# A branch product in three rounded passes, output products 512 columns wide, and the residual's load moved behind `w_out`

## The chip, the cores and the metric

One core of one Trainium2 chip runs the program once per measurement. The metric is device time in microseconds (us), lower is better. TensorE is called PE in the rows, VectorE DVE, ScalarE ACT, GpSimd POOL and SyncE SP.

## The reference, cut to what matters

Two blocks follow each other on 256 tokens of width 1024, all in float32. The first is a hybrid mixer with a residual and a layer norm, then a mixture of 32 experts (top 4), again with residual and norm. The change lies in the end of the mixer:

```python
merged = jax.nn.sigmoid(gate_sb) * (o_sb @ w_branch_sb) + jax.nn.sigmoid(gate_hg) * (o_hg @ w_branch_hgrn)
mix = merged @ w_out
h = layer_norm(ALPHA * x + mix, ln1_g, ln1_b)
logits = h @ router_w + router_b          # top 4 of 32 experts for each token
ffn = moe(h, ...)                         # w_up 1024x2048 and w_down 1024x1024 of each expert
h = layer_norm(ALPHA * h + ffn, ln2_g, ln2_b)
```

`w_branch_sb` and `w_branch_hgrn` are 512x1024, `w_out` is 1024x1024. The second block (attention, convolution, MLP) follows and is not touched.

## The kernel before

The program is cut into blocks of code, each with one stream per engine and a barrier between blocks: `first_mix`, `branches`, `experts`, `second_mix`, `output`. Within a block the order on each engine is the order of the source lines, and semaphores tie the engines together.

A float32 product is computed in one of two ways. Either the matmul reads float32 operands directly, or each operand is split into a rounded high part (ACT copies it to type fp32r, `high_half`) and the rest (DVE subtracts, `low_half`), and three matmuls of fp32r operands are added up: high by high, high by low, low by high (`PASSES`). The weights are split in halves of 1024 columns per partition; the table `SPLITS` numbers these halves, and `whi1`/`wlo1` are rings of four such halves. `high_half(n)` waits until half n-4 has been used (`half_used`), `low_half(n)` for the high part (`w_high1`), PE for the low part (`w_low1`).

In `branches` (line 887) PE computes four branch chunks into PSUM: chunks 0 and 1 (the first branch, `k.osbT` by `w_branch_sb`) with float32 operands through `feature_major`, chunks 2 and 3 (the second branch, `k.hgT`) in three passes. DVE multiplies chunks 0 and 1 into the gates, then per half of the merged vector multiplies chunk 2 or 3 and adds (`merged`), and ACT and DVE split the result into `ms` (the `x_hi` and `x_lo` of the rows; `rest` counts `x_low`). Then come the products with `w_out`: four chunks of 256 columns, in the order of `SPLITS`: chunks 0 and 1 with the first half of the inner dimension, chunks 0 and 1 with the second, the same for chunks 2 and 3. For each of the latter pair's halves PE goes token tile by token tile. DVE adds the residual (`summed`), norms (`normed`), and PE turns the result and computes the router's logits.

SP loads, in this order: `x` for the residual (into `k.h`, two loads of 512 KB), the four `w_out` chunks (1 MB each, rows of 1 KB), then the first nine expert chunks (2 MB each), which go into places that the mixer's buffers leave free, each behind a wait. `ln1_g` and `ln1_b` are loaded at the block's start from ACT's queue. `k.out_in` counts the four `w_out` loads together, so ACT's first copy of a `w_out` half waits for all four. In `experts` PE works through the chunks of 32 experts with nine places; SP refills a place once PE has used it.

Names in the rows: `ring` holds weights and gates, `in_hi`/`in_lo` are `whi1`/`wlo1`, `fbuf_sgq` holds `osbT` and `hgT`, `x_xT_xn` the merged vector, `ps` PSUM.

Of the kernel before, what the change touches and what calls it, by code (L numbers as in the profile page):

```python
# [22 lines left out]
P = 128  # L23
T = 256
TT = T // P
D = 1024
KD = D // P
CH = 256
# [117 lines left out]
FIRST = first_order()  # L146
N_FIRST = len(FIRST)
PE_BRANCH = 0
X_HG = 3
X_M = 4  # L150
X_H2 = 6


SPLITS = [("in", i, half) for i in range(N_IN) for half in range(2)]
S_BRANCH = len(SPLITS)
SPLITS += [("branch", c, half) for c in (2, 3) for half in range(2)]
S_OUT = len(SPLITS)
SPLITS += [("out", c, half) for pair in ((0, 1), (2, 3)) for half in range(2) for c in pair]

# [68 lines left out]
def load_first(k, sp, lo, hi):  # L228

    for i in range(lo, min(hi, N_FIRST)):  # L230
        src, kt, n = k.first[i]
        if i >= RING1:
            kind, c = FIRST[i - RING1]
            if kind == "ada":
                sp.wait_ge(k.ada_step, c // 2 + 1)
            elif kind == "in":
                sp.wait_ge(k.w_low1, 2 * c + 2)
        kind = FIRST[i][0]
        sp.dma_start(slot_first(k, i, kt, n), src).then_inc(k.out_in if kind == "out" else k.first_in[i % RING1], 16)
# [36 lines left out]
def split_half(k, pe, n, cols):  # L276

    pe.wait_ge(k.w_low1, n + 1)
    return [v[:, n % 4, :].rearrange("p (q c) -> p q c", c=cols) for v in (k.whi1, k.wlo1)]
# [607 lines left out]
def branches(nc, k, a):  # L887
# [17 lines left out]
    with k.ctx_block("branches") as blk:  # L905
        @blk.sync
        def _(sp):
            for t in range(TT):
                sp.dma_start(k.h[:, t, :], a["x"][0, t * P:(t + 1) * P, :]).then_inc(k.x_in, 16)
            load_first(k, sp, FIRST.index(("out", 0)), N_FIRST)  # L910
            load_expert(k, sp, a, 0, 0)
            sp.wait_ge(k.w_low1, S_OUT)
            load_expert(k, sp, a, 0, 1)
            sp.wait_ge(k.first_used, PE_BRANCH + 2)
            load_expert(k, sp, a, 0, 2)
            sp.wait_ge(merged, 2)
            load_expert(k, sp, a, 0, 6)
            sp.wait_ge(k.x_low, X_M + 1)
            load_expert(k, sp, a, 0, EXTRA)
            for c in (1, 2):  # L920
                sp.wait_ge(k.w_low1, S_OUT + 4 * c)
                load_expert(k, sp, a, 0, 2 + c)
            sp.wait_ge(out_done, 2)
            for i in (MORE, MORE + 1):
                load_expert(k, sp, a, 0, i)

        @blk.tensor
        def _(pe):
# [20 lines left out]
                return nc.tensor.matmul(k.ps[:, half, :], k.ones[:, :], k.diag[0][:, half * 512:(half + 1) * 512],  # L949
                                        start=True, stop=True)  # L950

            for c in range(2):
                w = first_arrived(k, pe, "branch", c)
                feature_major(nc, k.flat[:, c * 1024:(c + 1) * 1024], w, k.osbT, 4, 4).then_inc(k.first_used, 1)
            pe.wait_ge(k.x_low, X_HG)
            for c in (2, 3):
                for half in range(2):
                    w = split_half(k, pe, S_BRANCH + 2 * (c - 2) + half, 2 * CH)
                    for j in range(4):
                        for q in range(2):  # L960
                            for u, v in PASSES:
                                last = nc.tensor.matmul(k.flat[:, c * 1024 + j * T:c * 1024 + (j + 1) * T],
                                                        w[u][:, q, j * P:(j + 1) * P], xs[v][:, 2 * half + q, :],
                                                        start=(j % 2 == 0 and half == q == u == v == 0),
                                                        stop=(j % 2 == 1 and half == q == u == 1), skip_group_check=True)
                    last.then_inc(k.half_used, 1)

            def out_half(n, tiles):
                _, c, half = SPLITS[n]
                w = split_half(k, pe, n, CH)  # L970
                for t in tiles:
                    for q in range(4):
                        for u, v in PASSES:
                            last = nc.tensor.matmul(k.flat[:, t * D + c * CH:t * D + (c + 1) * CH],
                                                    ms[u][half][:, q, t * P:(t + 1) * P], w[v][:, q, :],
                                                    start=(c % 2 == half == q == u == v == 0),
                                                    stop=(c % 2 == half == 1 and q == 3 and u == 1), skip_group_check=True)
                return last

            for n in range(S_OUT, S_OUT + 4):  # L980
                pe.wait_ge(k.x_low, X_M + SPLITS[n][2])
                out_half(n, range(TT)).then_inc(k.half_used, 1)
            for t in range(TT):
                for n in range(S_OUT + 4, S_OUT + 8):
                    last = out_half(n, (t,))
                last.then_inc(out_done, 1)
            turn(0, 0)
# [26 lines left out]
        @blk.scalar  # L1014
        def _(act):
            def evacuate(t, half):
                act.wait_ge(hT_done, 2 * t + half + 1)
                n = 4 if t == 0 else 2
                act_copy(nc, hT[:, 4 * half:4 * half + n, t * P:(t + 1) * P],
                         k.ps[:, bank[t][half], 0:n * P].rearrange("p (k n) -> p k n", k=n)).then_inc(hT_ready, 1)  # L1020

            act.dma_start(k.g1, a["ln1_g"][0:1, :].to_broadcast([P, D])).then_inc(k.ln_in, 16)
            act.dma_start(k.b1, a["ln1_b"][0:1, :].to_broadcast([P, D])).then_inc(k.ln_in, 16)
            act_copy(nc, xs[0][:, 0:4, :], k.hgT).then_inc(k.x_high, 1)
            for n in range(S_BRANCH, S_OUT):
                high_half(nc, k, act, n)
            for n, row in enumerate((GATE1, GATE2)):
                for m in range(KD):
                    ins = nc.scalar.activation(k.diag[n][:, m * P:(m + 1) * P], k.ident[:, :], ACT.Copy,
                                               scale=k.mod[:, row + m:row + m + 1])  # L1030
            ins.then_inc(gd, 1)
            high_half(nc, k, act, S_OUT)
            for half in range(2):
                act.wait_ge(merged, half + 1)
                act_copy(nc, ms[0][half], k.xT[:, 4 * half:4 * half + 4, :]).then_inc(k.x_high, 1)
                for n in ((1, 2), (3, 4, 5, 6, 7))[half]:
                    high_half(nc, k, act, S_OUT + n)
            for t in range(TT):
                act.wait_ge(var, t + 1)
                nc.scalar.activation(k.root[:, t:t + 1], k.mv[:, t, 1:2], ACT.Sqrt, bias=k.eps[:, 0:1]).then_inc(root, 1)  # L1040
                evacuate(t, 0)
                evacuate(t, 1)
            for t in range(TT):
                act.wait_ge(negmax, t + 1)
                nc.scalar.activation(ex[:, t, :], lg[:, t, 0:E], ACT.Exp, bias=k.small[:, t:t + 1]).then_inc(expd, 1)
            act.wait_ge(gb_done, 1)
            act_copy(nc, k.gB[:, 0, :], k.flat[:, 0:1024])
            act.wait_ge(gT_done, 1)
            act.wait_ge(k.selT_zeroed, 1)
            act_copy(nc, k.selT[0:E, :], k.ps[0:E, 6, 0:T]).then_inc(k.selT_ready, 1)  # L1050
# [35 lines left out]
        def _(dve):  # L1086
# [4 lines left out]
                nc.vector.tensor_tensor(lo, x, hi.bitcast(F32), ALU.subtract).then_inc(k.x_low, 1)  # L1091

            link(nc.vector.memset(lg[:, :, E:E + 4], LARGE))
            rest(X_HG, xs[1][:, 0:4, :], k.hgT, xs[0][:, 0:4, :])
            for n in range(S_BRANCH, S_OUT):
                low_half(nc, k, dve, n)
            for c in range(2):
                f = k.flat[:, c * 1024:(c + 1) * 1024].rearrange("p (m t) -> p m t", t=T)
                g = gates[:, 4 * c:4 * c + 4, :]
                dve.wait_ge(k.first_used, PE_BRANCH + c + 1)  # L1100
                link(nc.vector.tensor_tensor(g, g, f, ALU.mult))
            for c in range(2):
                f = k.flat[:, 2048 + c * 1024:2048 + (c + 1) * 1024].rearrange("p (m t) -> p m t", t=T)
                g = gates[:, 8 + 4 * c:12 + 4 * c, :]
                dve.wait_ge(k.half_used, S_BRANCH + 2 * c + 2)
                link(nc.vector.tensor_tensor(g, g, f, ALU.mult))
                nc.vector.tensor_tensor(m[:, 4 * c:4 * c + 4, :], gates[:, 4 * c:4 * c + 4, :], g, ALU.add)\
                    .then_inc(merged, 1)
                low_half(nc, k, dve, S_OUT + 2 * c)
                rest(X_M + c, ms[1][c], m[:, 4 * c:4 * c + 4, :], ms[0][c])  # L1110
                low_half(nc, k, dve, S_OUT + 2 * c + 1)
            for n in range(4, 8):
                low_half(nc, k, dve, S_OUT + n)
            dve.wait_ge(k.x_in, 64)
# [1515 lines left out]
```

## Time and profile before

| | us |
|---|---|
| median of 3 runs | 1530.69 (1529.36 to 1530.76) |
| profiled execution, span from first to last instruction | 1528.8 |
| PE busy in the span | 1425.5 (93%) |
| `branches`, first PE product to the first expert product | 204.63 to 269.04 |
| expert stage on PE | 269 to about 1180 |

The page of the profiled execution gives its span and no other time of it; the span is 1.9 below the median of the runs. The page's 40 slices are 38 us each: slices 5 and 6 hold the block `branches`, slices 7 to 30 the experts. A busy PE in these rows is a PE with a matmul in its pipe, whose mean duration (280 ns for 256 columns) is longer than the distance at which matmuls follow each other; distances are read from first and last starts and counts.

### The profile page before, as it was taken

The page shows a single profiled execution, that of the slowest core. Times are in us where ns is not written, and L with a number is a line of the kernel's source. Part 1 is how long each engine was busy: PE and PEld are TensorE (multiplying, and loading weights), DVE is VectorE, ACT ScalarE, POOL GpSimd, SP SyncE. Part 2 cuts the span into 40 slices and gives each one's busy share as a digit, 9 for nine tenths or more (in the row PEclk, how much of TensorE's full clock was granted, in tenths as well). Part 3 has the DMA queues.
Part 4 walks back from the last instruction along what each step waited for, and adds up shares of the span by engine and source line. Part 5 has one row for each costly group of instructions (what it writes and reads, how often), then busy time and mean ns, then how long its engine had stood idle before and what let it go on. Part 6 is the DMA issues. An engine that isn't in the chain of part 4 may idle for free. (4 is left out here: it accounts for less than half of the span.)

```text
span 1528.8 us, 19771 instructions
## 1 busy us (share of the span) xinstructions
PE 1425.5 (93%) x7973; PEld 843.3 (55%) x7973; DVE 584.3 (38%) x978; ACT 450.0 (29%) x597; POOL 38.5 (3%) x80
## 2 busy tenths in 40 slices
PE   8999999999999999988988989989889899999998
PEld 7987798344344433323423433333334788888887
DVE  4985447211210210210210210210211685777765
ACT  4654543121121112111111111111111546553343
POOL 2000030000000000000000000000000022000000
PEclk9999999999999999999999999999999999999999
DMA  8597999899999999999999999999999461345552
GB/s 276 164 308 253 320 326 426 355 426 430 426 429 427 429 429 428 429 428 428 428 428 429 429 427 430 427 430 428 428 428 372 133 192 56 104 145 192 193 188 88
DMA packets 126901, 516.46 MB, mean 338 GB/s; under 512 B 6869, under 2 KB 95294, under 8 KB 102238
## 3 DMA queue, kind: packets, MB, share of 16 engines
q1 hardware_dynamic: 126558, 514.64, 84.5%
q8 instruction: 39, 0.64, 0.2%
q10 hardware_dynamic: 288, 1.05, 0.2%
q14 instruction: 16, 0.13, 0.0%
HBM read 514.62 MB, written 1.05 MB: 337 GB/s over the span
## 5 line engine op out<-in xcount | busy, mean ns | idle before, releaser
L1313 PE MATMUL ps<-ring,xg 128*64 128x512 f32 x1456 | 324.8, 595 | 25.5 <-DMA ring<-in_expert_w_up 22.4
L1462 DVE TENSOR_TENSOR glu<-ps,bupT 128x512 f32<-128x512 f32 x32 | 22.1, 692 | 719.8 <-PE ps L1322 719.8
L1313 PEld LDWEIGHTS ps<-ring,xg 128*64 128x64 f32 x1456 | 102.4, 137 | 242.3 <-issue 191.7
L88 ACT ACTIVATE hrow<-ps 128x1024 f32<-128x1024 f32 x32 | 32.8, 1024 | 473.1 <-PE ps L1313 473.1
L1338 PE MATMUL ps<-ring,act 128*64 128x512 f32 x608 | 136.4, 596 | 0.0
L2205 PE MATMUL ps<-h_halves,w_hi 128*128 128x512 f32 x352 | 124.2, 399 | 0.1
L2316 DVE TENSOR_TENSOR w_lo<-ring,w_hi 128x2048 fp32r<-128x2048 f32 x36 | 82.5, 2292 | 55.8 <-ACT w_hi L88 55.8
L1313 PE MATMUL ps<-more,xg 128*64 128x512 f32 x416 | 93.0, 595 | 8.7 <-DMA more<-in_expert_w_up 7.5
L2210 PE MATMUL ps<-h_halves,w_lo 128*128 128x256 f32 x348 | 97.7, 281 | 0.0
L88 ACT ACTIVATE w_hi<-ring 128x2048 fp32r<-128x2048 f32 (+1 forms) x38 | 70.8, 1866 | 70.7 <-PE ps L2210 34.6
L88 ACT ACTIVATE y<-ps 64x512 f32<-64x512 f32 x64 | 37.9, 593 | 182.1 <-PE ps L1338 181.7
L88 ACT ACTIVATE in_hi<-ring 128x1024 fp32r<-128x1024 f32 (+1 forms) x72 | 72.4, 1043 | 49.7 <-DMA ring<-in_w_in 25.9
L272 DVE TENSOR_TENSOR in_lo<-ring,in_hi 128x1024 fp32r<-128x1024 f32 x56 | 66.2, 1221 | 52.0 <-ACT in_hi L88 52.0
L1338 PEld LDWEIGHTS ps<-ring,act 128*64 128x64 f32 x608 | 41.3, 137 | 80.4 <-issue 71.4
L540 PE MATMUL ps<-x_hi,in_hi 128*128 128x256 f32 x272 | 78.7, 289 | 0.0
L540 PE MATMUL ps<-x_lo,in_hi 128*128 128x256 f32 x272 | 76.9, 283 | 0.0
L540 PE MATMUL ps<-x_hi,in_lo 128*128 128x256 f32 x272 | 76.9, 283 | 0.0
L2205 PEld LDWEIGHTS ps<-h_halves,w_hi 128*128 128x128 f32 x352 | 66.1, 188 | 16.8 <-DVE h_halves L2373 0.5
L1322 PE MATMUL ps<-ident,hrow 128*128 128x128 f32 x256 | 36.1, 284 | 38.9 <-ACT hrow L88 38.9
L1313 PEld LDWEIGHTS ps<-more,xg 128*64 128x64 f32 x416 | 29.5, 137 | 70.6 <-issue 58.0
L876 PE MATMUL ps<-keep_tri,h 128*128 128x128 f32 x544 | 67.5, 282 | 0.5 <-PEq L905 0.3
L1322 PEld LDWEIGHTS ps<-ident,hrow 128*128 128x128 f32 x256 | 30.9, 193 | 66.2 <-issue 66.2
(417 smaller groups left out, 2250.0 us busy)
## 6 DMA issues: line engine op xcount, KB each, us to landing
ring<-in_expert_w_up SPq DMA_DIRECT2D x91, 2048.0 KB, 36.5
ring<-in_expert_w_down SPq DMA_DIRECT2D x38, 2048.0 KB, 39.2
more<-in_expert_w_up SPq DMA_DIRECT2D x26, 2048.0 KB, 35.4
more<-in_expert_w_down SPq DMA_DIRECT2D x16, 2048.0 KB, 38.8
ring<-in_w_in SPq DMA_DIRECT2D x29, 1024.0 KB, 8.7
ring<-in_w_ada SPq DMA_DIRECT2D x24, 1024.0 KB, 5.9
x_xT_xn<-in_expert_w_up SPq DMA_DIRECT2D x11, 2048.0 KB, 36.9
ring<-in_w_gu SPq DMA_DIRECT2D x22, 1024.0 KB, 5.1
```

The costliest lines, as they stand in the source:

```text
L88: return nc.scalar.activation(out, x, ACT.Copy)
L272: nc.vector.tensor_tensor(k.wlo1[:, n % 4, :], w[:, half * 1024:(half + 1) * 1024], k.whi1[:, n % 4, :].bitcast(F32), ALU.subtract).then_i ...
L540: last = nc.tensor.matmul(out, left, right, start=(j == 0 and kq == 0 and m == 0), stop=(j == 1 and kq == KD - 1 and m == 2), skip_group_c ...
L876: last = nc.tensor.matmul(out, k.h[:, t, (q // 2) * 256 + q % 2:(q // 2 + 1) * 256:2], k.sel[:, t, :], start=(t == 0), stop=(t == TT - 1))
L1313: last = nc.tensor.matmul(up[a2 * CAP:(a2 + 1) * CAP, u, :], k.xg[:, q, h * CAP:(h + 1) * CAP], w[:, c:c + 512], start=(q == 0), stop=(q = ...
L1322: last = nc.tensor.transpose(turned[:, par, j * P:(j + 1) * P], k.hrow[:, hidden_columns(j, par)], k.ident[:, :])
L1338: last = nc.tensor.matmul(down[a2 * CAP:(a2 + 1) * CAP, :], k.act[:, h, m % 4, m // 4, :], w[:, c:c + 512], start=(m == 0), stop=(m == KF ...
L1462: link(nc.vector.tensor_tensor(k.glu[:, :, :, :], g, b[:, 0].to_broadcast(wide), ALU.add))
L2205: last = nc.tensor.matmul(out, w[0][:, q, s], k.hh[:, q, :, :].rearrange("p v t -> p (v t)"), start=(i == 0 and (c, half) != (0, 0)), stop ...
L2210: last = nc.tensor.matmul(out[:, 0:T], w[1][:, q, s], k.hhi[:, q, :], start=False, stop=(i == KD - 1), skip_group_check=True)
L2316: nc.vector.tensor_tensor(k.wlo[i % 2][:, :], k.ring[:, LATE[i % len(LATE)], :], k.whi[i % 2][:, :].bitcast(F32), ALU.subtract).then_inc(w ...
```

## The change

Four things are done. Chunk 1 of the first branch leaves `feature_major` and takes the three passes of chunks 2 and 3, so `SPLITS` gets two more halves and `osbT` is split (ACT copy, DVE `rest(X_SB)`). A product with `w_out` covers two neighbouring chunks, 512 columns, by reading two neighbouring ring halves; a pair of halves is waited for and released together. SP loads `x` behind `w_out`. On ACT and DVE the splits are put in another order: DVE does the first `w_out` half ahead of the second branch's products and sums.

```diff
-X_HG = 3
-X_M = 4
-X_H2 = 6
+X_SB = 3
+X_HG = 4
+X_M = 5
+X_H2 = 7
 SPLITS = [("in", i, half) for i in range(N_IN) for half in range(2)]
 S_BRANCH = len(SPLITS)
-SPLITS += [("branch", c, half) for c in (2, 3) for half in range(2)]
+SPLITS += [("branch", c, half) for c in (1, 2, 3) for half in range(2)]
 S_OUT = len(SPLITS)
 SPLITS += [("out", c, half) for pair in ((0, 1), (2, 3)) for half in range(2) for c in pair]
 
...
     with k.ctx_block("branches") as blk:
         @blk.sync
         def _(sp):
+            load_first(k, sp, FIRST.index(("out", 0)), N_FIRST)
             for t in range(TT):
                 sp.dma_start(k.h[:, t, :], a["x"][0, t * P:(t + 1) * P, :]).then_inc(k.x_in, 16)
-            load_first(k, sp, FIRST.index(("out", 0)), N_FIRST)
             load_expert(k, sp, a, 0, 0)
             sp.wait_ge(k.w_low1, S_OUT)
             load_expert(k, sp, a, 0, 1)
-            sp.wait_ge(k.first_used, PE_BRANCH + 2)
+            sp.wait_ge(k.first_used, PE_BRANCH + 1)
             load_expert(k, sp, a, 0, 2)
...
-            for c in range(2):
-                w = first_arrived(k, pe, "branch", c)
-                feature_major(nc, k.flat[:, c * 1024:(c + 1) * 1024], w, k.osbT, 4, 4).then_inc(k.first_used, 1)
-            pe.wait_ge(k.x_low, X_HG)
-            for c in (2, 3):
+            w = first_arrived(k, pe, "branch", 0)
+            feature_major(nc, k.flat[:, 0:1024], w, k.osbT, 4, 4).then_inc(k.first_used, 1)
+            for c in (1, 2, 3):
+                pe.wait_ge(k.x_low, X_SB if c == 1 else X_HG)
+                of = 4 if c == 1 else 0
                 for half in range(2):
-                    w = split_half(k, pe, S_BRANCH + 2 * (c - 2) + half, 2 * CH)
+                    w = split_half(k, pe, S_BRANCH + 2 * (c - 1) + half, 2 * CH)
                     for j in range(4):
                         for q in range(2):
                             for u, v in PASSES:
                                 last = nc.tensor.matmul(k.flat[:, c * 1024 + j * T:c * 1024 + (j + 1) * T],
-                                                        w[u][:, q, j * P:(j + 1) * P], xs[v][:, 2 * half + q, :],
+                                                        w[u][:, q, j * P:(j + 1) * P], xs[v][:, of + 2 * half + q, :],
                                                         start=(j % 2 == 0 and half == q == u == v == 0),
                                                         stop=(j % 2 == 1 and half == q == u == 1), skip_group_check=True)
                     last.then_inc(k.half_used, 1)
 
             def out_half(n, tiles):
                 _, c, half = SPLITS[n]
-                w = split_half(k, pe, n, CH)
+                pe.wait_ge(k.w_low1, n + 2)
+                w = [v[:, n % 4:n % 4 + 2, :].rearrange("p c (q n) -> p c q n", n=CH) for v in (k.whi1, k.wlo1)]
                 for t in tiles:
                     for q in range(4):
                         for u, v in PASSES:
-                            last = nc.tensor.matmul(k.flat[:, t * D + c * CH:t * D + (c + 1) * CH],
-                                                    ms[u][half][:, q, t * P:(t + 1) * P], w[v][:, q, :],
-                                                    start=(c % 2 == half == q == u == v == 0),
-                                                    stop=(c % 2 == half == 1 and q == 3 and u == 1), skip_group_check=True)
+                            last = nc.tensor.matmul(
+                                k.flat[:, t * D + c * CH:t * D + (c + 2) * CH].rearrange("p (c n) -> p c n", c=2),
+                                ms[u][half][:, q, t * P:(t + 1) * P], w[v][:, :, q, :],
+                                start=(half == q == u == v == 0), stop=(half == 1 and q == 3 and u == 1),
+                                skip_group_check=True)
                 return last
 
-            for n in range(S_OUT, S_OUT + 4):
+            for n in (S_OUT, S_OUT + 2):
                 pe.wait_ge(k.x_low, X_M + SPLITS[n][2])
-                out_half(n, range(TT)).then_inc(k.half_used, 1)
-            for t in range(TT):
-                for n in range(S_OUT + 4, S_OUT + 8):
+                out_half(n, range(TT)).then_inc(k.half_used, 2)
+            for t in range(TT):
+                for n in (S_OUT + 4, S_OUT + 6):
                     last = out_half(n, (t,))
                 last.then_inc(out_done, 1)
...
 
-                for n in ((1, 2), (3, 4, 5, 6, 7))[half]:
+                for n in ((2, 3), (4, 5, 6, 7))[half]:
                     high_half(nc, k, act, S_OUT + n)
...
             link(nc.vector.memset(lg[:, :, E:E + 4], LARGE))
+            rest(X_SB, xs[1][:, 4:8, :], k.osbT, xs[0][:, 4:8, :])
+            for n in range(S_BRANCH, S_BRANCH + 2):
+                low_half(nc, k, dve, n)
             rest(X_HG, xs[1][:, 0:4, :], k.hgT, xs[0][:, 0:4, :])
-            for n in range(S_BRANCH, S_OUT):
+            for n in range(S_BRANCH + 2, S_BRANCH + 4):
                 low_half(nc, k, dve, n)
             for c in range(2):
                 f = k.flat[:, c * 1024:(c + 1) * 1024].rearrange("p (m t) -> p m t", t=T)
                 g = gates[:, 4 * c:4 * c + 4, :]
-                dve.wait_ge(k.first_used, PE_BRANCH + c + 1)
+                if c == 0:
+                    dve.wait_ge(k.first_used, PE_BRANCH + 1)
+                else:
+                    for n in range(S_BRANCH + 4, S_OUT):
+                        low_half(nc, k, dve, n)
+                    dve.wait_ge(k.half_used, S_BRANCH + 2)
                 link(nc.vector.tensor_tensor(g, g, f, ALU.mult))
+            low_half(nc, k, dve, S_OUT)
             for c in range(2):
                 f = k.flat[:, 2048 + c * 1024:2048 + (c + 1) * 1024].rearrange("p (m t) -> p m t", t=T)
                 g = gates[:, 8 + 4 * c:12 + 4 * c, :]
-                dve.wait_ge(k.half_used, S_BRANCH + 2 * c + 2)
+                dve.wait_ge(k.half_used, S_BRANCH + 2 * c + 4)
                 link(nc.vector.tensor_tensor(g, g, f, ALU.mult))
                 nc.vector.tensor_tensor(m[:, 4 * c:4 * c + 4, :], gates[:, 4 * c:4 * c + 4, :], g, ALU.add)\
                     .then_inc(merged, 1)
-                low_half(nc, k, dve, S_OUT + 2 * c)
+                if c == 0:
+                    low_half(nc, k, dve, S_OUT + 1)
                 rest(X_M + c, ms[1][c], m[:, 4 * c:4 * c + 4, :], ms[0][c])
-                low_half(nc, k, dve, S_OUT + 2 * c + 1)
+                low_half(nc, k, dve, S_OUT + 2 + c)
```

The order on DVE, before, from the second gate product to the norm (L1101 gates of the first branch, L1106 and L1107 product and sum of the second, L272 a weight half's rest, L1091 an activation's rest):

```order
L1101 TENSOR_TENSOR ring<-ring,ps 128x1024 [waits first_used,chain_dve]
L1106 TENSOR_TENSOR ring<-ring,ps 128x1024 [waits half_used,chain_dve]
L1107 TENSOR_TENSOR x_xT_xn<-ring 128x1024 [waits chain_dve]
L272 TENSOR_TENSOR in_lo<-ring,in_hi 128x1024 [waits w_high1]
L1091 TENSOR_TENSOR x_lo<-x_xT_xn,x_hi 128x1024 [waits x_high]
L272 TENSOR_TENSOR in_lo<-ring,in_hi 128x1024 [waits w_high1]
L1106 TENSOR_TENSOR ring<-ring,ps 128x1024 [waits half_used]
```

and of the change (L1116 gates, L1122 and L1123 product and sum, L273 a weight half's rest, L1098 an activation's rest):

```order
L1116 TENSOR_TENSOR ring<-ring,ps 128x1024 [waits half_used]
L273 TENSOR_TENSOR in_lo<-ring,in_hi 128x1024 [waits w_high1,chain_dve]
L1122 TENSOR_TENSOR ring<-ring,ps 128x1024 [waits half_used]
L1123 TENSOR_TENSOR x_xT_xn<-ring 128x1024 [waits chain_dve]
L273 TENSOR_TENSOR in_lo<-ring,in_hi 128x1024 [waits w_high1]
L1098 TENSOR_TENSOR x_lo<-x_xT_xn,x_hi 128x1024 [waits x_high]
L273 TENSOR_TENSOR in_lo<-ring,in_hi 128x1024 [waits w_high1]
L1122 TENSOR_TENSOR ring<-ring,ps 128x1024 [waits half_used]
```

The rest of a `w_out` half has moved ahead of the first product and sum of the second branch. The order on SP, before, from the block's start:

```order
L909 DMA h<-in_x 128x1024 x2
L239 DMA ring<-in_w_out 128x8x256 x4
L1223 DMA ring<-in_expert_w_up 128x4096
L1223 DMA ring<-in_expert_w_up 128x4096 [waits w_low1]
L1223 DMA ring<-in_expert_w_up 128x4096 [waits first_used]
```

and of the change:

```order
L240 DMA ring<-in_w_out 128x8x256 x4
L911 DMA h<-in_x 128x1024 x2
L1240 DMA ring<-in_expert_w_up 128x4096
L1240 DMA ring<-in_expert_w_up 128x4096 [waits w_low1]
L1240 DMA ring<-in_expert_w_up 128x4096 [waits first_used]
```

The two loads of `x` stand behind the four of `w_out`; what follows has the places it had.

## Rows read from the trace of the kernel before

**Rows 1.** The page's slices: busy tenths of the DMA engines, and their rate.

```profile
DMA  8597999899999999999999999999999461345552
GB/s 276 164 308 253 320 326 426 355 426 430 426 429 427 429 429 428 429 428 428 428 428 429 429 427 430 427 430 428 428 428 372 133 192 56 104 145 192 193 188 88
```

**Rows 2.** Windows of the expert stage: PE, PEld, DVE, ACT, POOL busy, clock, DMA share, GB/s.

```profile
260.00:280.00 20.00, 18.80 (x106) 10.19 (x108) 6.98 (x28) 7.06 (x10) 0.00 (x0) 1.00 0.75 294
...
480.00:500.00 20.00, 19.91 (x94) 6.47 (x90) 0.00 (x0) 2.50 (x4) 0.00 (x0) 1.00 1.00 426
...
1120.00:1140.00 20.00, 15.04 (x72) 5.13 (x69) 0.00 (x0) 1.94 (x3) 0.00 (x0) 1.00 1.00 426
```

**Rows 3.** Waits of PE in the expert stage: total us, times, longest.

```profile
PE ps L1313 <- DMA ring<-in_expert_w_up: 22.4, 19, 1.3
PE ps L1313 <- DMA more<-in_expert_w_up: 7.5, 6, 1.3
```

**Rows 4.** Windows of 2 us where the expert stage begins, same columns.

```profile
266.00:268.00 2.00, 1.67 (x15) 1.52 (x13) 1.12 (x7) 0.60 (x1) 0.00 (x0) 1.00 0.99 387
...
270.00:272.00 2.00, 2.00 (x12) 0.69 (x10) 1.06 (x2) 1.97 (x3) 0.00 (x0) 1.00 0.01 2
...
274.00:276.00 2.00, 2.00 (x12) 0.64 (x10) 0.00 (x0) 0.00 (x0) 0.00 (x0) 1.00 0.86 221
```

**Rows 5.** Timeline of SP's queue: start us, us, line, what is issued.

```profile
204.59 0.81 SPq L909 DMA_DIRECT2D h<-in_x  x2
205.44 11.72 SPq L239 DMA_DIRECT2D ring<-in_w_out  x4
...
272.90 3.74 SPq L1223 DMA_DIRECT2D ring<-in_expert_w_down  x2
```

**Rows 6.** Matmuls by source line: ns min/median/max, first and last start us.

```profile
L329 PE MATMUL ps<-fbuf_sgq,ring x64: 379/379/455, 204.6 to 218.3; 128*128 128x256 f32 x64
...
L962 PE MATMUL ps<-x_hi,in_hi x32: 280/283/467, 218.3 to 229.7; 128*128 128x256 f32 x32
...
L974 PE MATMUL ps<-in_hi,x_hi x64: 283/283/283, 230.0 to 252.7; 128*128 128x256 f32 x64
```

**Rows 7.** The same for a line of the block `output`, fp32r operands, 512 columns.

```profile
L2075 PE MATMUL ps<-w_hi,mlp_hi x88: 389/389/398, 1464.8 to 1524.0; 128*128 128x512 f32 x88
```

**Rows 8.** The second load of `x`, then windows with DMA share and GB/s last.

```profile
L909 SPq DMA_DIRECT2D h<-in_x x1: 426/426/426, 205.0 to 205.0; - x1
...
DMA to landing us min/median/max: 8.8/8.8/8.8
...
208.00:210.00 2.00, 2.00 (x11) 1.77 (x10) 2.00 (x2) 2.00 (x3) 1.94 (x2) 1.00 1.00 404
...
218.00:220.00 2.00, 2.00 (x17) 1.92 (x16) 1.21 (x1) 0.00 (x0) 1.15 (x4) 1.00 1.10 348
...
246.00:248.00 2.00, 2.00 (x19) 2.00 (x18) 1.45 (x3) 0.00 (x0) 0.00 (x0) 1.00 1.03 426
```

**Rows 9.** Timeline of ACT: copies of `w_out` halves, idle time before and its releaser.

```profile
225.97 1.07 ACT L88 ACTIVATE in_hi<-ring 128x1024 fp32r<-128x1024 f32 x1 [10.91 <-DMA ring<-in_w_out]
...
238.93 1.06 ACT L88 ACTIVATE in_hi<-ring 128x1024 fp32r<-128x1024 f32 x1 [1.81 <-PE ps L974]
```

**Rows 10.** Timeline of DVE in the same stretch.

```profile
224.54 1.22 DVE L1106 TENSOR_TENSOR ring<-ring,ps 128x1024 f32<-128x1024 f32 x1 [4.52 <-PE ps L962]
225.79 1.22 DVE L1107 TENSOR_TENSOR x_xT_xn<-ring 128x1024 f32<-128x1024 f32 x1
227.06 1.23 DVE L272 TENSOR_TENSOR in_lo<-ring,in_hi 128x1024 fp32r<-128x1024 f32 x1
228.21 1.22 DVE L1091 TENSOR_TENSOR x_lo<-x_xT_xn,x_hi 128x1024 fp32r<-128x1024 f32 x1
...
247.58 0.69 DVE L1120 SCALAR_TENSOR_TENSOR h<-h,ps 128x512 f32<-128x512 f32 x1 [0.52 <-PE ps L974]
...
253.27 0.69 DVE L1120 SCALAR_TENSOR_TENSOR h<-h,ps 128x512 f32<-128x512 f32 x1 [0.41 <-PE ps L974]
```

More of the change, by code:

```diff
@@ L1023, in _ @@
             act.dma_start(k.b1, a["ln1_b"][0:1, :].to_broadcast([P, D])).then_inc(k.ln_in, 16)
+            act_copy(nc, xs[0][:, 4:8, :], k.osbT).then_inc(k.x_high, 1)
+            for n in range(S_BRANCH, S_BRANCH + 2):
+                high_half(nc, k, act, n)
             act_copy(nc, xs[0][:, 0:4, :], k.hgT).then_inc(k.x_high, 1)
-            for n in range(S_BRANCH, S_OUT):
+            for n in range(S_BRANCH + 2, S_BRANCH + 4):
                 high_half(nc, k, act, n)
@@ L1031, in _ @@
             ins.then_inc(gd, 1)
-            high_half(nc, k, act, S_OUT)
+            for n in range(S_BRANCH + 4, S_OUT + 2):
+                high_half(nc, k, act, n)
             for half in range(2):
@@ L1093, in _ @@
             link(nc.vector.memset(lg[:, :, E:E + 4], LARGE))
+            rest(X_SB, xs[1][:, 4:8, :], k.osbT, xs[0][:, 4:8, :])
+            for n in range(S_BRANCH, S_BRANCH + 2):
+                low_half(nc, k, dve, n)
             rest(X_HG, xs[1][:, 0:4, :], k.hgT, xs[0][:, 0:4, :])
-            for n in range(S_BRANCH, S_OUT):
+            for n in range(S_BRANCH + 2, S_BRANCH + 4):
                 low_half(nc, k, dve, n)
```

## The prediction

> **What bounds the kernel now.** I read the page's slices first. From slice 10 to 29 the DMA engines are at nine tenths or more and move about 428 GB/s [rows 1]: the expert stage streams its weights at a steady rate. The windows tell who is ahead in that stage: PE is nearly full at 480 us, but at 1120 us it works 15.04 of 20 us while the DMA share is 1.00 in both [rows 2], and PE's own waits there are for expert chunks [rows 3]. So the stage ends when the stream of weights ends, and a PE that starts earlier only waits longer at its end, unless the stream itself starts earlier.
>
> The stream has one hole. At 266 us the engines are full, at 270 us they stand (share 0.01), at 274 us they run again [rows 4]. The nine places are full by then, and the next load goes out at 272.90, when PE has used the first chunk [rows 5]. The hole is about 5 us long. Hence the rule of this case: whatever moves the first expert product moves the stream, and with it everything behind, one for one, as long as the gain stays below 5 us. The question is what the change does to the end of the mixer.
>
> There PE has no gap between 204.6 and 253 us: 64 records of the float32 branch products, then 96 of the three passes, then 192 of `w_out` [rows 6]. DVE starts the second token tile's sum at 253.27, and norm, router and gather follow from that one time. I take this start as the mark; its shift is the shift of the result.
>
> **PE's work.** The float32 records run from 204.6 to 218.3, 13.7 us for two chunks, so one chunk takes 6.86 us. The 96 products of two three-pass chunks last until 230.0, 11.7 us, so one takes 5.85. Chunk 1 gains 1.0 us. The 192 products of `w_out` last from 230.0 to 253.07, 120 ns each [rows 6]. At 512 columns the nearest row is the fp32r line of the block `output`: 264 products (three such rows of 88) from 1464.8 to about 1524.6, 227 ns each [rows 7]. So 96 of 227 ns are 21.8 us instead of 23.04, a gain of 1.3. (Bounds: nothing, if 512 cost twice 120 ns; 2.4 us, if the distance were 215 ns, which is what the float32 records of 256 columns show at 13.7/64.) PE therefore has 2.3 us less to do, and would gain no more than that if nothing made it wait.
>
> For this term the rows give 120 ns at 256 columns and 227 ns at 512. The Trainium skill's page "TensorE: Matmul & The Clock Gate", section "Back-to-back issue gap", puts the distance at N/2.4 + 2.5 ns, so that two halves and one whole differ by only the 2.5 ns. By that page the wider products would gain 0.2 us, an estimate, and rows 6 differ from its figure for 256 columns.
>
> **When `w_out` lands.** ACT's first copy of a `w_out` half waits for all four loads and starts at 225.97 [rows 9]. The second load of `x`, issued at 204.97, lands 8.8 us later, at 213.8 [rows 8]. The four MB of `w_out` then take 12.2 us to 225.97, some 345 GB/s. Moving `x` behind takes 1.05 MB from the front; at the 404 GB/s of the window at 208 us [rows 8] that is 2.6 us, so `w_out` is there at 223.4. `ln1_g` and `ln1_b` come from ACT's queue and still share the engines. Bounds: 225.97 if nothing is won, 221.4 if half of the 9.2 us up to 213.8 go away. I take 223.4, since the two kinds of loads share one stream that never stands. `x` itself then lands near 226, and DVE needs it only after 244: free. The expert loads behind keep the bytes ahead of them: free.
>
> **The new wait.** Until now the splitting of `w_out` hid behind the second branch: DVE had both product and sum done (224.54, 225.79) when the first `w_out` half came, and its rest started at 227.06, 1.09 us after ACT's copy [rows 9, 10]. In the change the rest of a `w_out` half stands ahead of the product and sum on DVE, so `merged`, ACT's split of it and PE's first `w_out` product all wait for the load. Counting from that rest's start S = 223.4 + 1.09 = 224.5, with 1.15 us from one plain DVE step to the next and 1.25 into a dependent one [rows 10] and 1.06 for an ACT copy [rows 9]:
> - product S+1.2, sum S+2.4 to S+3.7, half 1's rest, activation's rest S+4.9 to S+6.1. PE's first `w_out` pair starts at S+6.1 = 230.6. PE has finished the branches at 204.6 + 6.9 + 3 x 5.85 = 229.0 and waits 1.5 us.
> - next rest S+6.0, product S+7.1, sum S+8.4 to S+9.6, ACT's copy to S+10.7, activation's rest to S+11.9, last rest to S+13.1. The first pair ends at 230.6 + 5.43 = 236.0, the second can start at S+13.1 = 237.6: a wait of 1.6.
> - ring halves are now released in pairs. Before, ACT copied a half 0.26 us after one chunk had been used, at 238.93 [rows 9], and PE had other halves meanwhile. Now the last two halves wait for the second pair to end, at 243.0. Two ACT copies and two rests later (0.26 + 1.1 + 2.36 = 3.7) they are there, at 246.7, while PE has work for 2.71 us of the first token tile: a wait of 1.0.
>
> The first tile ends at 246.7 + 2.7 = 249.4, the second 5.43 later at 254.9. DVE, from the first tile's last sum on, needs 5.3 us (247.58 to 253.27 less the 0.41 it waited) [rows 10] and is free just then. The mark comes at 255.1 instead of 253.27: **1.8 us later** (2.3 us saved, 4.1 us of new waits).
>
> What else is moved costs nothing. Chunk 1's new splits, one ACT copy of 1.06 and three DVE steps of 1.2 us [rows 9, 10], stand first in the block and end some 5 us into it, under PE's chunk 0 of 6.9 us; the splits that they push back lie under chunks 1 and 2, 11.7 us. Expert loads 1 to 8 are released up to 2.6 us later, but several loads stand queued at each of those times, and the hole comes after all of them. The 16 gate copies on ACT stay under PE's chunks 1 and 2.
>
> The expert stage then starts 1.8 us later, the hole grows to 7 us, and the stream's end follows. Against the profiled execution: span 1528.8 + 1.8 = 1530.6. Against the median, which is 1.9 above that span: **1532.5 us**.
>
> **Rivals.** A: `w_out` lands by 221, and the new order does not wait for it. Then DVE waits for PE's chunks instead: the first pair starts at 229.0, the second, behind product, sum, copy and rests of PE's fourth chunk, at 235.3, the mark at 252.8, a gain of 0.5 us: 1530.2. For it speaks that engines at 246 us move 426 GB/s where the window at 218 us, with `w_out`'s rows of 1 KB, has 348 [rows 8]; at the higher rate its 4.19 MB would take 9.8 instead of 12.2 us and be there at 221.0. Against it stands the row itself: the small rows are slow. The Trainium skill's page "DMA: Bandwidth & Descriptors", section "Specifications", holds pieces from 512 B on to move at line rate. By that rule this rival would hold; the windows of rows 8 do not agree.
>
> B: nothing waits, and PE's 2.3 us come through: 1528.4. It needs the splits to be ready although DVE has six steps and ACT a copy between PE's branch chunk and its use, of which rows 10 show each step.
>
> C, on the other side: `w_out` is not earlier, since its 1 KB rows and the two `ln1` loads fill the engines from the start. Then S = 227.06, and the chain above gives 257.7: 4.4 us slower, 1535.1. Every us of the landing after 221 is one us of the result; from 224.7 on the loss exceeds 3.06 us. For it speaks that at 218 us, with `x` long landed, the engines are full at a share of 1.10 and still move only 348 GB/s [rows 8].
>
> D: the change does not reach the result, since the stream's end is set by something behind the hole: no change, 1530.7. Rows 2 and 4 speak against it.
>
> **How the numbers follow.** What a measurement can tell from no change is about 0.2%, 3.06 us. My case (`w_out` between 222.4 and 224.4, so 0.8 to 2.8 us slower) gets 0.52, A 0.18, B 0.09, C 0.15, D 0.06. Slower by over 0.2% are C and the upper edge of mine: 0.17. Faster by over 0.2% needs more than PE can save, or B with a distance of 215 ns at 512 columns: 0.06. Within 0.2%: 0.77. The range from 1528.3 to 1535.5 takes in A, D, my case, C at its price and half of B, with 0.4 us for the spread of the runs.
>
> **What would show it.** In the profile of the changed kernel: ACT's first copy of a `w_out` half near 223.4, ended by the DMA; PE idle three times, 1.0 to 1.6 us each, ahead of line 976, where it had no gap; products of 512 columns 227 ns apart; the mark near 255.1; SP's refill near 274.7 instead of 272.90, and the DMA engines' hole longer by the same. It is wrong if `w_out` lands outside 222.4 to 224.4, if PE shows no idle time there, or if the end of the expert stage does not move with the mark.

## The result, and the profile after

| | before | the change |
|---|---|---|
| median, 20 runs each (us) | 1530.27 (1528.69 to 1531.81) | 1532.02 (1530.98 to 1534.64) |
| ratio | | 1.0014, 95% interval 1.0008 to 1.0020 |
| span of the profiled execution (us) | 1528.8 | 1529.2 |
| block `branches`: first PE product | 204.63 | 202.57 |
| `w_out` there (ACT's first copy), from that product | 21.34 | 18.71 |
| the mark (DVE's sum of the second tile), from that product | 48.64 | 51.21 |
| refill of the first expert place, from that product | 68.27 | 70.78 |

The kernel became slower by 2.1 us by the ratio (1.2 to 3.1). In its profiled execution the block before `branches` happened to end 2.06 us earlier; nothing in that block changed, and the first product of `branches` starts between 203.3 and 204.8 us in all other profiles of this study. So spans of single executions hide the effect, and times are counted here from PE's first product of the block.

PE's timeline in the change, the first product of the block and the two gaps that the profile shows later (in brackets the idle time before, and what ended it):

```profile
202.57 0.46 PE L330 MATMUL ps<-fbuf_sgq,ring 128*128 128x256 f32 x1 [0.94 <-PEq L393]
...
228.83 0.50 PE L976 MATMUL ps<-in_hi,x_hi 128*128 128x512 f32 x1 [1.85 <-DVE x_lo L1098]
...
245.27 0.50 PE L976 MATMUL ps<-in_hi,x_hi 128*128 128x512 f32 x1 [0.89 <-DVE in_lo L273]
```

Where [rows 6] had one line of products behind the other, PE now stands 1.85 us ahead of the first `w_out` product, for the rest of the merged vector, and 0.89 us ahead of the last pair, for the rest of a weight half. ACT's and DVE's timelines show what these wait for, and SP's the loads and the refill:

```profile
221.28 2.01 ACT L88 ACTIVATE in_hi<-ring 128x1024 fp32r<-128x1024 f32 x2 [4.37 <-DMA ring<-in_w_out]
...
241.77 2.01 ACT L88 ACTIVATE in_hi<-ring 128x1024 fp32r<-128x1024 f32 x2 [3.46 <-PE ps L976]
```

```profile
222.81 1.23 DVE L273 TENSOR_TENSOR in_lo<-ring,in_hi 128x1024 fp32r<-128x1024 f32 x1 [3.51 <-ACT in_hi L88]
223.95 1.21 DVE L1122 TENSOR_TENSOR ring<-ring,ps 128x1024 f32<-128x1024 f32 x1
225.20 1.23 DVE L1123 TENSOR_TENSOR x_xT_xn<-ring 128x1024 f32<-128x1024 f32 x1
226.34 1.22 DVE L273 TENSOR_TENSOR in_lo<-ring,in_hi 128x1024 fp32r<-128x1024 f32 x1
227.55 1.23 DVE L1098 TENSOR_TENSOR x_lo<-x_xT_xn,x_hi 128x1024 fp32r<-128x1024 f32 x1
...
253.78 0.69 DVE L1137 SCALAR_TENSOR_TENSOR h<-h,ps 128x512 f32<-128x512 f32 x1
```

```profile
202.53 8.80 SPq L240 DMA_DIRECT2D ring<-in_w_out  x4
211.37 4.61 SPq L911 DMA_DIRECT2D h<-in_x  x2
...
273.35 0.37 SPq L1240 DMA_DIRECT2D ring<-in_expert_w_down  x1
```

DVE stands 3.51 us for ACT's copy, which had stood 4.37 for the load, and the second branch's first chunk lies finished in PSUM for the last 1.1 us of that and throughout the rest of the weight half: its product starts 21.38 us behind PE's first product of the block, where with DVE's order of before it starts at 19.13 (shown with that experiment). Only then come product, sum and the activation's rest. In [rows 10] product and sum ran while the load came and ACT copied, and the rest at 227.06 followed on both. The DMA engines' hole before the refill, in [rows 4] a dip around 270, is wide open now (the last two columns are DMA share and GB/s):

```profile
266.00:268.00 2.00, 1.67 (x14) 1.51 (x14) 0.78 (x6) 0.60 (x1) 0.00 (x0) 1.00 0.10 41
...
270.00:272.00 2.00, 2.00 (x12) 0.71 (x10) 1.54 (x3) 1.97 (x3) 0.00 (x0) 1.00 0.00 0
...
274.00:276.00 2.00, 2.00 (x12) 0.63 (x10) 0.00 (x0) 0.00 (x0) 0.00 (x0) 1.00 0.89 221
```

It opens earlier because this block began earlier, and closes with the refill. Behind it nothing is made up for: from the first to the last expert product the trace has 914.4 us here and 914.5 before, and PE's waits for the stream in that stage are within 0.2 us of those in [rows 3]:

```profile
PE ps L1330 <- DMA ring<-in_expert_w_up: 22.2, 19, 1.3
PE ps L1330 <- DMA more<-in_expert_w_up: 7.5, 6, 1.3
```

One thing stands in this profile that the prediction did not have. The windows of the first `w_out` pair (the clock is the third number from the end):

```profile
228.00:230.00 2.00, 1.17 (x5) 0.94 (x6) 2.00 (x3) 1.42 (x2) 0.00 (x0) 0.95 0.94 401
230.00:232.00 2.00, 2.00 (x6) 1.58 (x5) 1.97 (x2) 0.00 (x0) 0.00 (x0) 0.50 1.10 467
232.00:234.00 2.00, 2.00 (x8) 1.56 (x7) 0.88 (x2) 1.06 (x1) 0.00 (x0) 0.69 1.02 434
```

Behind the 1.85 us gap the granted clock fell to half, 1.2 GHz, for some 3.4 us.

### The profile page after: what moved, and what is told of

Same layout as the page of the kernel before. It is cut to its first block and busy times, and to the rows that moved or that the text cites. A ratio compares the mean times of both kernels' runs of the same rounds, so it can differ in the third digit from the quotient of the medians.

```text
span 1529.2 us, 19619 instructions
## 1 busy us (share of the span) xinstructions
PE 1425.9 (93%) x7893; PEld 838.8 (55%) x7893; DVE 587.7 (38%) x981; ACT 452.3 (30%) x600; POOL 42.1 (3%) x80
## 5 line engine op out<-in xcount | busy, mean ns | idle before, releaser
L273 DVE TENSOR_TENSOR in_lo<-ring,in_hi 128x1024 fp32r<-128x1024 f32 x58 | 68.7, 1222 | 56.6 <-ACT in_hi L88 56.6
```

Of the source, the lines that this page charges most:

```text
L273: nc.vector.tensor_tensor(k.wlo1[:, n % 4, :], w[:, half * 1024:(half + 1) * 1024], k.whi1[:, n % 4, :].bitcast(F32), ALU.subtract).then_i ...
```

## The experiments

Theory: the time is lost because DVE's order makes the first `w_out` pair wait for the load (first gap), and the pairing makes the second and last pairs wait for two halves; PE's work itself became shorter. Rival: the loss is PE's own work, in the third pass or in the wider products. All times below stand beside the kernel before on the same chip; "mark" is counted from PE's first product of the block, 48.64 before and 51.21 in the change.

**`x` back in front.** SP's order of before, all else of the change:

```diff
-            load_first(k, sp, FIRST.index(("out", 0)), N_FIRST)
             for t in range(TT):
                 sp.dma_start(k.h[:, t, :], ...)
+            load_first(k, sp, FIRST.index(("out", 0)), N_FIRST)
```

> The change with x loaded ahead of w_out again, all else of the change kept. The mark is the start of DVE's sum for the second token tile, counted from PE's first product of the block: 48.6 us before, 51.2 in the change. My theory (the split of w_out stands ahead of the second branch on DVE, so the landing of w_out sets the mark, one us for one us): ACT's first copy of a w_out half moves from 18.7 to about 21.3 us after the block's start, PE's gap ahead of the w_out products grows from 1.9 to about 4.4 us, the mark goes to 53.7, and the time to about 4.5 us over before (ratio 1.003). Rival (the loss lies in PE's own work, in the third pass or in the wider products): mark 51.2 and time as in the change, 1.0013.

Measured: ratio 1.0025 (1.0015 to 1.0035), mark 53.86, `w_out` there at 21.39. ACT, PE and the mark in its timeline:

```profile
225.99 2.01 ACT L88 ACTIVATE in_hi<-ring 128x1024 fp32r<-128x1024 f32 x2 [7.06 <-DMA ring<-in_w_out]
```

```profile
233.54 0.50 PE L976 MATMUL ps<-in_hi,x_hi 128*128 128x512 f32 x1 [4.52 <-DVE x_lo L1098]
```

```profile
258.46 0.69 DVE L1137 SCALAR_TENSOR_TENSOR h<-h,ps 128x512 f32<-128x512 f32 x1
```

The landing moves by 2.68 us and the mark by 2.65. The load decides, and without the move of `x` the change would have its mark 5.2 us late; the time is then 3.8 us over before (2.3 to 5.4).

**The move of `x` alone**, in the kernel before:

```diff
+            load_first(k, sp, FIRST.index(("out", 0)), N_FIRST)
             for t in range(TT):
                 sp.dma_start(k.h[:, t, :], ...)
-            load_first(k, sp, FIRST.index(("out", 0)), N_FIRST)
```

> The kernel before with x loaded behind w_out and nothing else. My theory: w_out lands 2.5 us earlier (ACT's first copy 18.7 us after the block's start instead of 21.3), nothing waits for it, the mark stays at 48.6 within 0.2 and the time within 0.1% of before. Rival (the late x itself delays the norm or the expert loads): the mark or the time goes up by 1 us or more.

Measured: ratio 0.9996 (0.9987 to 1.0005), mark 48.64, `w_out` there at 18.52. By itself the move gives nothing, since there nothing waits for `w_out`.

**Chunk 1 alone**, with products of 256 columns (`x` stays behind `w_out`, which by the run above gives nothing by itself):

```diff
-            low_half(nc, k, dve, S_OUT)
...
-                if c == 0:
-                    low_half(nc, k, dve, S_OUT + 1)
+                low_half(nc, k, dve, S_OUT + 2 * c)
                 rest(X_M + c, ...)
-                low_half(nc, k, dve, S_OUT + 2 + c)
+                low_half(nc, k, dve, S_OUT + 2 * c + 1)
...
-                out_half(n, range(TT)).then_inc(k.half_used, 2)
+                out_half(n, range(TT)).then_inc(k.half_used, 1)
```

(with the 256-column `out_half`, its loops and ACT's order of before).

> The three-pass chunk 1 and x behind w_out, but products of 256 columns, each ring half released by itself, and DVE's order of before (product, sum, then the rest of a w_out half). My theory: the splits of chunk 1 are hidden, PE runs without a gap from the block's start to the mark, the mark comes 1.0 us earlier than before, at 47.6, time 1.0 us under before (ratio 0.9993). Rival (the third pass and its extra splits cost time): mark at 48.6 or later.

Measured: ratio 0.9988 (0.9979 to 0.9997), mark 47.49. Its whole list of PE's waits from the block's start to the mark is one row, at the start:

```profile
PE ps L330 <- PEq L393: 0.9, 1, 0.9
```

No gap, and 1.15 us gained: the third pass is a gain and its splits are hidden. That half of the rival falls.

**DVE's order of before**, all else of the change: the DVE part of the diff above.

> The change with DVE's order of before (product, sum, rest of the first w_out half, activation's rest, rest of the second half) and all else of the change. My theory: the first w_out pair starts at 24.8 us instead of 26.3, PE's gap ahead of it shrinks from 1.9 to about 0.4 us and TensorE keeps its full clock there, the waits of 0.6 and 1.0 us ahead of the second and the last pair stay, the mark comes at 48.4, time within 0.5 us of before. Rival (the loss is PE's own work in the wider products): mark at 51, as in the change.

Measured: ratio 0.9996 (0.9987 to 1.0005), mark 48.93, half a microsecond later than expected. The first gap is 0.83 us, twice what was expected, the second 0.19, the last 0.89. DVE's product is now released by PE, and starts 19.13 us behind the block's first product (204.34 here):

```profile
223.47 1.22 DVE L1121 TENSOR_TENSOR ring<-ring,ps 128x1024 f32<-128x1024 f32 x1 [2.41 <-PE ps L963]
```

```profile
229.58 0.47 PE L976 MATMUL ps<-in_hi,x_hi 128*128 128x512 f32 x1 [0.83 <-DVE in_lo L273]
```

The product starts 2.25 us earlier than in the change, and the mark comes 2.28 earlier, with the wide products in place; so the rival's other half falls too. In this profile the refill came 21.5 us behind the mark, where all others have 19.5 to 19.6. Its windows show why:

```profile
262.00:264.00 2.00, 2.00 (x11) 2.00 (x11) 1.30 (x6) 1.34 (x2) 0.00 (x0) 0.50 1.06 451
...
266.00:268.00 2.00, 2.00 (x11) 1.86 (x9) 0.00 (x0) 0.00 (x0) 0.00 (x0) 0.50 0.64 270
```

The clock was at half during the router and the gather. The same kernel was profiled a second time, to tell whether that belongs to it.

> The kernel of the change with DVE's order of before, a second look. In its first profile TensorE's granted clock was halved from 261 to 268 us, in the router's part, and the refill came 21.5 us after the mark instead of 19.6. If that is a chance event of single executions, the mark stays at 48.9 and the refill comes 19.6 us after it. If it belongs to this kernel, the halved stretch is there again.

Measured: mark 48.96, refill 19.54 behind it, clock 1.00 throughout that part. So the halved stretch does not come with every execution of this kernel; what brings it is open.

**The second pair's halves released one by one**, all else of the change (`out_single` is the 256-column `out_half` of before, for both token tiles):

```diff
-            for n in (S_OUT, S_OUT + 2):
-                pe.wait_ge(k.x_low, X_M + SPLITS[n][2])
-                out_half(n, range(TT)).then_inc(k.half_used, 2)
+            pe.wait_ge(k.x_low, X_M)
+            out_half(S_OUT, range(TT)).then_inc(k.half_used, 2)
+            pe.wait_ge(k.x_low, X_M + 1)
+            for n in (S_OUT + 2, S_OUT + 3):
+                out_single(n).then_inc(k.half_used, 1)
```

> The change with the second pair's products (chunks 0 and 1, second half of the inner dimension) as two groups of 256 columns, each ring half released after its own group; all else of the change, the late first pair too. My theory (releasing halves in pairs makes the wait ahead of the last pair): PE's gap of 0.9 us ahead of the last pair goes, the mark comes at 49.3 us after the block's start, 50.2 if the clock halves after the first gap as in the change, instead of 51.2, and the time falls 1 to 2 us below the change (0.5 to 1.5 over before). Rival (the last halves are late because DVE and ACT are busy, not because of the release): gap and mark stay.

Measured: ratio 0.9992 (0.9984 to 1.0001), mark 50.51. Only the first gap (2.03 us) is left, so the release made the last one. The clock fell behind that gap:

```profile
232.00:234.00 2.00, 2.00 (x7) 1.52 (x6) 1.94 (x2) 0.00 (x0) 0.00 (x0) 0.50 0.96 410
```

The mark lies 0.3 us behind where it was expected for a halved clock, but the time does not follow it; it was measured again, below.

**Both repairs**: DVE's order of before and the halves released one by one.

> The two repairs together: DVE's order of before and the second pair's halves released one by one; three passes for chunk 1, 512 columns for the other three pairs, x behind w_out. My theory: only a gap of 0.8 us ahead of the first pair is left, the mark comes at 47.5 us after the block's start, 1.1 before that of the kernel before, and the time at 0.999 of before. Since the version with 256 columns throughout has its mark at 47.5 too, the wider products then give nothing: what they save on PE is eaten by waiting for two halves at once. Rival (wide products are worth their 1.3 us once the waits are gone): mark at 46.7 or earlier.

Measured: ratio 0.9980 (0.9971 to 0.9988), mark 47.65, one gap of 0.83 us. The mark is where it was expected; the time is 2 us better than it.

**`w_out` without company:**

```diff
-            act.dma_start(k.g1, a["ln1_g"][0:1, :].to_broadcast([P, D])).then_inc(k.ln_in, 16)
-            act.dma_start(k.b1, a["ln1_b"][0:1, :].to_broadcast([P, D])).then_inc(k.ln_in, 16)
...
                 sp.dma_start(k.h[:, t, :], ...)
+            sp.dma_start(k.g1, a["ln1_g"][0:1, :].to_broadcast([P, D])).then_inc(k.ln_in, 16)
+            sp.dma_start(k.b1, a["ln1_b"][0:1, :].to_broadcast([P, D])).then_inc(k.ln_in, 16)
```

> The change with the two loads of ln1_g and ln1_b taken from ACT's queue and issued on SP's behind x, so that w_out has the DMA engines to itself. My theory (one us of the landing is one us of the mark until the landing no longer decides): ACT's first copy at 16.1 us after the block's start instead of 18.7, the first pair at 24.4 with no gap, a wait of about 1 us ahead of the second and of the last pair, mark at 48.3 instead of 51.2, time 2.9 us below the change and 0.3 below before. Rival (the landing is not what counts, the order on DVE costs by itself): mark at 50 or later although w_out is early.

Measured: ratio 1.0000 (0.9991 to 1.0010), mark 48.62. ACT's first copy starts at 16.16 and is released by PE, no longer by the load:

```profile
219.91 1.06 ACT L88 ACTIVATE in_hi<-ring 128x1024 fp32r<-128x1024 f32 x1 [2.10 <-PE ps L965]
```

PE's first pair has no gap, the second 0.93, the last 0.89. Same order on DVE as in the change, and 2.6 us less at the mark: with the load early enough, the late first pair is gone. `w_out` lands at 15.28, 3.4 us earlier, so the last part of that gain finds nothing that waits for it. At the mark the ln loads are thus worth as much here as `x` was. While `w_out` was in flight the rate did not rise (DMA share and GB/s last):

```profile
210.00:212.00 2.00, 2.00 (x16) 1.90 (x15) 2.00 (x3) 2.00 (x8) 1.91 (x3) 1.00 1.11 351
```

**Four kernels once more, on one chip**, because two times had not followed their marks:

> The change itself once more, on the same chip as the next three. By the marks measured so far (51.2 us after the block's start against 48.6 before) it should lie 2.6 us over before, 1.0017; a profile should show the mark at 51.2 within 0.3 and the stages behind it as long as before (914.5 us from the first to the last expert product).

> 256 columns throughout, three passes for chunk 1, DVE's order of before, x behind w_out, once more. By its mark (47.5) 1.15 us under before, 0.9992.

> The change with the second pair's halves released one by one, once more. By its mark (50.5) 1.9 us over before, 1.0012. The first measurement gave 0.9992 with an interval up to 1.0001, which the mark does not explain. If marks rule, this one comes out above 1.000; if something behind the mark is shorter in this kernel, it comes out under 1.000 again and the profile shows a stage behind the mark that is shorter.

> Both repairs, once more. By its mark (47.65) 1.0 us under before, 0.9994, and level with the version of 256 columns; the first measurement gave 0.998 with an interval of 0.9971 to 0.9988. If marks rule, this one comes out between 0.9985 and 1.000 and within 0.1% of the 256-column version; if wider products gain more than the mark shows, it is again 1 us or more under that version.

| | mark, first and second profile | ratio, first | ratio, second |
|---|---|---|---|
| the change | 51.21, 51.20 | 1.0014 | 1.0017 (1.0008 to 1.0025) |
| chunk 1 alone | 47.49, 47.50 | 0.9988 | 0.9991 (0.9982 to 1.0000) |
| second pair's halves apart | 50.51, 49.18 | 0.9992 | 1.0004 (0.9994 to 1.0013) |
| both repairs | 47.65, 47.66 | 0.9980 | 0.9988 (0.9979 to 0.9997) |

The marks of three kernels repeat to 0.02 us. That of the third differs by 1.33 us, and only its first profile had the halved clock. In its second measurement it lies above 1.000, as its mark asks, though with an interval that still holds 1.000. In the second profile of the change the first pair ran at full clock, and there the predicted second gap appeared:

```profile
231.03 0.50 PE L976 MATMUL ps<-in_hi,x_hi 128*128 128x512 f32 x1 [1.87 <-DVE x_lo L1098]
...
238.14 0.47 PE L976 MATMUL ps<-in_hi,x_hi 128*128 128x512 f32 x1 [1.33 <-DVE in_lo L273]
...
247.45 0.50 PE L976 MATMUL ps<-in_hi,x_hi 128*128 128x512 f32 x1 [0.89 <-DVE in_lo L273]
```

At half clock the pair ends when the next one's halves come anyway; so the clock cost the change nothing at the mark, and costs 1.3 us where the second gap is repaired. The kernel with both repairs has again the lowest median, though only 0.2 us under that of chunk 1 alone. Behind its mark one stage is shorter in both profiles, a loop of the block `output` that no edit touches (first and last start; before, then both repairs):

```profile
L2205 PE MATMUL ps<-h_halves,w_hi x352: 389/398/499, 1340.6 to 1464.5; 128*128 128x512 f32 x176
```

```profile
L2234 PE MATMUL ps<-h_halves,w_hi x352: 391/392/494, 1339.2 to 1460.7; 128*128 128x512 f32 x176
```

The loop takes 121.6 us instead of 123.9, with its products a little closer, at the same granted clock. These 2.3 us are about what the first measurement has beyond the mark (2.1). The second lies 0.9 beyond it, within what marks alone were expected to give, so the times do not settle what the loop is worth. Why this kernel's products stand closer is open; no run here tells.

So two versions come out below both kernels, by 0.1 to 0.2%: chunk 1 alone with 256 columns (0.9988 and 0.9991) and both repairs (0.9980 and 0.9988). Three of the four intervals end below 1.000, the fourth at it. By the mark they are level within 0.2 us.

## Why the prediction was right

- **The rule of the case** (the hole makes the mark's shift the result's) holds. The refill follows the mark by 19.5 to 19.6 us in every profile with a full clock between the two, and the expert stage lasts 914.4 to 914.8 us in all profiles but one (915.5, the change's second).
- **PE's work** is as costed. Chunk 1 gained its 1.0 (1.15 measured by itself). The last products of the change follow each other 227 ns apart, so the wide products save the 1.3 us of the sum, and not the 0.2 that stands beside it as an estimate.
- **The landing** was put 18.8 us behind the block's start and came at 18.71.
- **The waits** were put at 1.5, 1.6 and 1.0 us, between starts. The profile's idle times at full clock, 1.87, 1.33 and 0.89, count from the modelled end of a product, which lies behind the point where the next one could have started. From start to start PE loses more. The first pair starts 26.28 us into the block, and at 24.25 where nothing waits (chunk 1 alone): 2.03. From the first pair to the second, 24 products at 227 ns would take 5.45 us and the lines above show 7.11: 1.66. From there to the last pair, 36 products would take 8.17 and it shows 9.31: 1.14. That is 4.8 us, where the sum had 4.1.
- **The mark** was to come 1.8 us later and came 2.57 later. These 0.7 us of waits are what is missing, and two terms of the sum made them. DVE's rest of the first half was to start 1.09 us behind the start of ACT's copy, the distance in [rows 9, 10], and took 1.53 in all six profiles with this order. And the chain from there to the mark was put at about 30.6 and measured 30.97. Why the rest starts late is open: it starts 0.47 us after ACT's copy ends, where the row of before started 0.02 after. It waits for two semaphores and the row of before for one, but that alone is not it, since an earlier row of the same line with the same two starts 0.10 us after its copy:

```profile
213.99 1.04 ACT L88 ACTIVATE in_hi<-ring 128x1024 fp32r<-128x1024 f32 x1
```

```profile
215.13 1.23 DVE L273 TENSOR_TENSOR in_lo<-ring,in_hi 128x1024 fp32r<-128x1024 f32 x1 [2.34 <-ACT in_hi L88]
```

- **The result**, 1532.5 forecast and 1532.02 measured, is nearer than the mark deserves, and that is luck. The runs of before had a median 0.4 lower in 20 runs than in 3, and a mark 2.57 us later asks for 1532.8 from there. The measured slowdown of 2.1 (1.2 to 3.1) cannot tell 1.8 from 2.57; the marks do.
- **The idle times** were to be three, of 1.0 to 1.6 us. The first profile has two, since the half clock stretched the first pair over the second wait; no step of the forecast had that clock in it.

Of the rivals, A needed the load 16.4 us behind the block's start; `w_out` without company made that true (15.28), and the mark then came out level with before (48.62; 0.5 better had been computed). A's ground, a higher rate for `w_out`'s rows, did not come even then: 351 GB/s. B falls with the gaps. C did not come about, but `x` back in front is its case: mark 5.2 us later, where the sum for C had 4.4, short by the same two terms. D falls with the refill and the unchanged length of the expert stage.

## What to carry to other kernels

Putting a step earlier on an engine that works in order makes all that stands behind it wait for that step's input. Before moving the split of a load ahead of other work, compare when the load lands with when that work is ready, in us. Fewer, wider instructions that take two buffers at once also release them at once: 1.3 us saved in matmuls came back here as two waits that cost 1.7 and 1.1 us. To price a wait on PE, compare starts with starts; the idle time beside a row was 0.2 to 0.3 us less than what the wait cost.

## What was not expected of the hardware

- After a gap of 1.85 to 4.5 us ahead of the first `w_out` pair, the granted clock fell to half (1.2 GHz, products of 512 columns 427 ns apart instead of 227) for some 3.4 us in three of five profiles with such a gap, and stayed full in two (gaps of 1.87 and 1.91). A 7 us stretch of it also came in the router's part with no gap over 0.5 us ahead of it, in one of two profiles of one kernel.
- Of DVE's rows that wait for ACT's copy and for a second semaphore, one started 0.47 us after the copy ended, in all six profiles with this order, and another of the same line 0.10 us after; a row with one wait started 0.02 us after. What makes the difference is open.
- An untouched loop of 700 matmuls ran 2.3 us (2%) shorter in one kernel, in both of its profiles, at the same granted clock.
